# Starting the expert dot products of each layer after the first head's search instead of the second's

**Profile.** How to read it: one execution, slowest core, us unless ns; L and a number is a source line. 1 busy time by engine, 2 the same in 40 slices (tenths; PEclk the granted TensorE clock), 3 DMA queues, 4 the chain that set the end, 5 groups by cost and what they waited for, 6 DMA issues and landing times. The chain is left out here.

```text
span 3332.3 us, 36525 instructions
## 1 busy us (share of the span) xinstructions
PE 2269.1 (68%) x13236; PEld 1188.6 (36%) x13236; DVE 2008.4 (60%) x4963; ACT 891.0 (27%) x2054; POOL 1359.9 (41%) x911
## 2 busy tenths in 40 slices
PE   5999899877755555555555555489887575555555
PEld 2568577675411111111111111258687441111111
DVE  2334811366577787778777776434524667778775
ACT  1212732213222222222222221222632232222221
POOL 1213043424544444444444444134164454444441
PEclk7999999988977677778777777699998787777777
DMA  6812012316899999999999999472133599999996
GB/s 263 316 48 101 14 64 89 127 53 246 328 421 421 421 421 421 421 421 421 421 421 416 421 421 418 156 287 102 38 134 125 203 344 421 421 421 421 421 421 288
DMA packets 140360, 978.02 MB, mean 293 GB/s; under 512 B 18064, under 2 KB 19122, under 8 KB 23700
## 3 DMA queue, kind: packets, MB, share of 16 engines
q0 software_dynamic: 110592, 805.36, 58.7%
q1 hardware_dynamic: 26576, 169.29, 13.6%
q10 hardware_dynamic: 3012, 1.04, 0.1%
HBM read 974.48 MB, written 1.15 MB: 293 GB/s over the span
## 5 line engine op out<-in xcount | busy, mean ns | idle before, releaser
L1697 PE MATMUL ps<-arena 64*64 64x512 f32 x6144 | 1080.8, 836 | 834.2 <-ACT arena L1440 832.9
L1376 POOL DMA_INDIRECT arena<-in_peer_rows,arena x768 | 903.0, 1176 | 1035.7 <-PE ps L1697 933.6
L1584 DVE SCALAR_TENSOR_TENSOR arena<-arena 128x1024 f32<-128x1024 f32 x768 | 942.0, 1235 | 387.7 <-DMA arena<-in_peer_rows,arena 386.5
L1697 PEld LDWEIGHTS ps<-arena 64*64 64x64 f32 x6144 | 251.7, 172 | 1634.9 <-ACT arena L1440 1338.4
L631 POOL TENSOR_TENSOR mixer_w_low<-arena,mixer_w_high 128x2048 fp32r<-128x2048 f32 x66 | 308.7, 4678 | 509.8 <-ACT mixer_w_high L652 509.7
L1440 ACT ACTIVATE arena<-ident,arena 128x64 f32<-128x64 f32 x768 | 225.4, 340 | 417.8 <-DVE arena L1609 416.6
L1469 ACT ACTIVATE arena<-arena 128x2 f32<-128x2 f32 x384 | 78.0, 203 | 943.7 <-DVE arena L1584 943.2
L356 PE MATMUL ps<-mixer_h_high,mixer_w_high 128*128 128x512 f32 (+1 forms) x704 | 151.6, 359 | 30.7 <-PEq L163 20.7
L1609 DVE TENSOR_TENSOR arena<-arena 128x2 f32<-128x2 f32 x384 | 82.1, 214 | 141.5 <-ACT arena L1469 133.7
L652 ACT ACTIVATE mixer_w_high<-arena 128x2048 fp32r<-128x2048 f32 x66 | 125.8, 1907 | 90.9 <-PEq L990 90.9
L356 PE MATMUL ps<-mixer_h_low,mixer_w_high 128*128 128x512 f32 (+1 forms) x704 | 141.6, 344 | 0.0
(11 more groups left out here) (226 smaller groups left out, 3059.5 us busy)
## 6 DMA issues: line engine op xcount, KB each, us to landing
arena<-in_w_in SPq DMA_DIRECT2D x54, 1024.0 KB, 4.9
arena<-in_w_ada SPq DMA_DIRECT2D x48, 1024.0 KB, 8.6
arena<-in_peer_w_q SPq DMA_DIRECT2D x16, 1024.0 KB, 5.1
arena<-in_peer_rows,arena POOLq DMA_INDIRECT x768, 22.5
arena<-in_w_out SPq DMA_DIRECT2D x8, 1024.0 KB, 4.8
arena<-mod SPq DMA_DIRECT2D x12, 512.0 KB, 7.3
arena<-in_na_bias SPq DMA_DIRECT2D x2, 2048.0 KB
arena<-in_w_br_a SPq DMA_DIRECT2D x4, 1024.0 KB, 4.8
```

Source lines behind the costliest of these rows:

```text
L1376: pool.indirect_dma_start(out=rows[buf_of(n)], out_offset=None, in_=table, in_offset=bass.IndirectOffsetOnAxis(ap=idx[:, t % 2, s:s + 1], ...
L1584: dve.scalar_tensor_tensor(out=rows[b][:, 0:D], in0=rows[b][:, 0:D], scalar=1.0, in1=h2[:, t, :], op0=ALU.mult, op1=ALU.mult, accum_out=ac ...
L1697: ins = pe.matmul(acc(t)[side, bank, :], diag[own, n % ND, :], rows[b][own, D + half * 512:D + (half + 1) * 512], start=n % SLOTS == 0, st ...
```

**Starting point.**

- time, median of 3 runs: 3332.07 us (3331.12 to 3340.6)
- the profiled execution: its own time: 3334.13 us
- its span: 3332.3 us
- TensorE matmuls busy: 2269.1 us, 68%
- VectorE busy: 2008.4 us, 60%
- GpSimd busy: 1359.9 us, 41%
- ScalarE busy: 891.0 us, 27%
- gathers (queue q0), share of 16 DMA engines: 58.7%, 805.36 MB

**Reference program.**

```python
def peer(h, w_q, sub_keys, u_tab, v_tab):
    q = (hf @ w_q).reshape(n, PEER_HEADS, 2, PEER_DKEY // 2)          # 8 heads, two halves
    s = jnp.einsum('nhpd,pkd->nhpk', q, sub_keys)
    s_top, i_top = lax.top_k(s, K)                                    # K = 16 of 128 keys
    cand = s_top[:, :, 0, :, None] + s_top[:, :, 1, None, :]
    cand_idx = i_top[:, :, 0, :, None] * PEER_NKEYS + i_top[:, :, 1, None, :]
    best, pos = lax.top_k(cand.reshape(n, PEER_HEADS, K * K), K)
    idx = jnp.take_along_axis(cand_idx.reshape(n, PEER_HEADS, K * K), pos, axis=-1)
    g = softmax_f32(best)
    def chunk(args):                                                  # 128 tokens
        u = jnp.take(u_tab, ic, axis=0)
        a = jax.nn.gelu(jnp.einsum('cd,chkd->chk', hc, u), approximate=False)
        v = jnp.take(v_tab, ic, axis=0)
        return jnp.einsum('chk,chkd->cd', a * gc, v)
```

**Modification.** Only head 0 is searched before the first group. Head 1's seven pieces are put ahead of head 2's, and in the eight groups of head 0 VectorE takes two pieces per group instead of one. ScalarE's Exp for the gates follows: head 0 alone ahead of group 0, head 1 at group 4, head 2 at group 7; before it was heads 0 and 1 ahead of group 0 and head 2 at group 4. Head 3 and those after it are searched where they were. In both layers the same is done.

```diff
@@ ScalarE
             for g in range(NQT * GROUPS):
                 routing(GS * g - 1)
                 routing(GS * g)
-                if g % HG == 4 and g // HG + 2 < N_HEADS:
+                if g == 4:
+                    act.wait_ge(exp_in, 2)
+                    act.activation(gate[:, 0, 1, :], bv[:, 1, :], ACT.Exp).then_inc(exp_out, 1)
+                if g == HG - 1 or g % HG == 4 and g > HG and g // HG + 2 < N_HEADS:
                     H = g // HG + 2
                     act.wait_ge(exp_in, H + 1)
                     act.activation(gate[:, H // PEER_H % 2, H % PEER_H, :], bv[:, H % PEER_H, :], ACT.Exp).then_inc(exp_out, 1)
                 if g == 0:
-                    for H in range(2):
-                        act.wait_ge(exp_in, H + 1)
-                        act.activation(gate[:, 0, H, :], bv[:, H, :], ACT.Exp).then_inc(exp_out, 1)
+                    act.wait_ge(exp_in, 1)
+                    act.activation(gate[:, 0, 0, :], bv[:, 0, :], ACT.Exp).then_inc(exp_out, 1)
@@ VectorE
-            for H in range(2):
-                for _ in experts_of(H):
-                    pass
+            for _ in experts_of(0):
+                pass
             experts, ending = iter(()), iter(())
             for g in range(NQT * GROUPS):
                 H = g // HG
@@
                     experts = experts_of(H + 2) if H + 2 < N_HEADS else iter(())
+                    if g == 0:
+                        experts = chain(experts_of(1), experts)
                     gates(H)
@@
                 for n in range(GS * g, GS * (g + 1)):
                     dot(n)
                 next(experts, None)
+                if g < HG:
+                    next(experts, None)
                 next(ending, None)
```

More of the change, by code:

```diff
@@ L10 @@
 from contextlib import ExitStack
+from itertools import chain
 import numpy as np
```

**Outcome.** The kernel now needs 0.76% more time.

The changed kernel takes 3360.76 us (3357.3 to 3363.04, four runs), the kernel before 3336.0 us in all its runs with it. The ratio is 1.0076, with a 95% interval of 1.0063 to 1.0088: about 25 us more.

What follows compares the result with a forecast made beforehand. TensorE was taken to set the pace at the start of each layer's slots. A start 5 us earlier over both layers, less 3 us given back, made 2 us less: 3330 us, range 3322 to 3336 us.

Steps and rivals of the forecast that it cites:

- the early start: At each layer's start, TensorE's first slot was to come earlier without head 1's search before it, 5 us in all.
- The 2 and 3 us that were forecast for TensorE's first slot: Earlier start of TensorE's first slot: some 2 us in layer 0 and some 3 us in layer 1.
- the landings of the first two gathers: At each layer's start, first rows were estimated to land 4 us after the issue, the second 2.5 us later.
- some of this is given back: In head 0's groups, second search pieces and extra table loads were to cost 3 us over both layers.
- TensorE is busy 9.97 of 10 us: A stretch inside head 0, read as TensorE setting the pace, with the DMA engines at 0.85.
- Table loads: ScalarE loading its Exp and Gelu tables once more in each layer, about 2.6 us, within the 3 us taken back.
- The sentence on the slower side: Longer groups and table loads wholly in TensorE's dot-to-diagonal chain: 4 us more per layer than gained, 3342 us; slower: 0.06.

**Why the prediction was wrong.**

The prediction was 3330 us, in a range of 3322 to 3336 us, with 0.06 for slower by over 0.3%. Measured were 3360.76 us, slower by 0.76%.

**The main cause.** Head 1's search, about 10 us of VectorE work in each layer, was put into the eight groups of head 0, two pieces of search in a group where there had been one, between the two dots of a group and the multiplication by the gate. ScalarE writes its diagonals only after that multiplication, and TensorE waits for them. When both heads were searched before the first dot as before, and the same amount of search work was put into the groups a second time, the kernel took 3365.7 us (ratio 1.0095). So the loss does not need the early start; the work in the groups is enough for all of it. GpSimd's passes, 2.4 us each, that make the low part of the query weights, have a part in it. With the passes cut to 8 of 128 columns (0.45 us) in both kernels, the changed one took 3336.16 us and the one before 3324.32 us: the gap fell from 25 us to 10 to 12 us. So, as near as the noise allows, somewhat more than half of the loss needs the search work together with the long passes, and the rest is search work that stands in the path even without them.

**Right in kind: the early start is worth little.** Most of head 1's 10 us were expected to be lost to waits for gathers. They were, and more: the first dot moved only 1.0 us ahead in layer 0. The 2 and 3 us that were forecast for TensorE's first slot became 1.35 us later in layer 0 and, counted from the first gather, 0.6 us earlier in layer 1. The terms that were mis-sized are the landings of the first two gathers, put at 4 and 6.5 us after the first issue; no row was given for either. The first dot started 7.3 us after the issue in layer 0 and 5.4 us in layer 1, the second 9.7 and 9.55 us. With two pieces behind it that used up the lead. (By the forecast's own terms the second dot of layer 1 would end near 2640.0 and not 2640.5 us, which changes nothing here.)

**The step that failed: "some of this is given back", 3 us in all.** The second pieces were said to run mostly while VectorE waits for a Gelu behind a query. That holds for a group whose Gelu stands behind ScalarE's copy of a query, such as group 1 in layer 0, where VectorE still waited 6.0 us after the pieces. It does not hold for the groups between. There the Gelu is ready within 0.3 to 0.5 us of the second dot, and the gate multiplication waits for the pieces. The trace of the kernel before showed which groups these are: in layer 0 VectorE waited 6.92, 6.94 and 8.38 us for the Gelu in groups 1, 4 and 7, 1.35 us in group 6, 0.72 us in group 3, and not at all in the other three. From the end of group 1's gate multiplication to the end of group 2's, layer 0 took 5.6 us before (2.35 us of it the multiplication itself, held by a pass of GpSimd) and 7.5 us after, and on to the end of group 3's 4.4 and 8.7 us. Over head 0's groups the stretch grew from 61.8 to 72.8 us in layer 0 and from 53.5 to 65.1 us in layer 1: 22.6 us, where 3 us had been put.

**What "TensorE is busy 9.97 of 10 us" did not show.** That was read from 800 to 810 us in the kernel before and taken as the pace of the whole stretch. Over all of head 0's groups TensorE was busy 54.75 of 61.8 us in layer 0 and 40.75 of 53.5 us in layer 1, and it is full only as long as ScalarE feeds it. ScalarE does the diagonals, the query copies and the score copies in one order. When the gate multiplication of group 3 came late, the score copies behind its diagonals came late too, and TensorE stood for 6.14 us; from 800 to 810 us it was busy for 5.09 us in the changed kernel. Its waits in the stretch, the first slot's aside, went from 6.9 to 16.0 us in layer 0 and from 12.7 to 22.4 us in layer 1.

**What was left out: VectorE and GpSimd in each other's way.** In the changed kernel an operation of 0.2 us took 2.64 us at 797.00 and another 2.96 us at 805.37, each until a GpSimd pass of 2.4 us had ended; with the passes cut they took 0.23 and 0.18 us. The Trainium skill states this on its page "SBUF — State Buffer", section "Who interferes with whom": a VectorE instruction with two SBUF inputs, or in a two-port mode, and a GpSimd instruction that reads SBUF exclude each other for a whole instruction. The traces agree on the waiting: the tensor_tensor and the tensor_scalar were held to the end of the pass. The forecast had no term for it. The kernel before was held nearly as long (8.0 against 8.2 us in layer 0, 8.4 against 10.3 us in layer 1), and it gained 0.25% from the cut. But before, group 3's gate multiplication in layer 0 was done 2 us ahead of the pass at 805.34, and the pass held a dot of group 4, which had 6.94 us to spare. The second pieces pushed group 3 behind the pass.

**Table loads.** The additional change of ScalarE's tables between Exp and Gelu in head 0's groups was priced inside the 3 us. Taking it away again gave 3361.35 us, no gain. That small term was not where the time went.

**The sentence on the slower side** had the right mechanism, longer groups in the chain from dot to diagonal, and a wrong size: 4 us a layer over the early start's gain, where 13.4 and 10.5 us were measured. It is also smaller than its own terms. Head 1's search of 10 us lying wholly in the chain, with 2.6 us of table loads and less 2 or 3 us of earlier start, is about 10 us a layer. And 4 us in each of two layers on 3332 us is 3340 us, not 3342 us.

What stays open is how much of the fall from 25 us to 10 to 12 us is the holds alone. The cut shortens GpSimd's own path to its gathers and TensorE's wait for the low parts as well, so that pair of runs bounds the share of the holds and does not measure it by itself. The place of the second piece within a group counts for a part with full passes: moving it behind the gate multiplication gave 3352.04 us, some 8 us better, with intervals that overlap slightly. With cut passes the same move gave 3329.95 against 3336.16 us, and in those two profiled executions it shortened no stretch (65.8 and 54.8 us against 65.3 and 55.1 us); only TensorE's first slot came 2.0 us sooner after the first gather in each layer.

**What to carry to other kernels.**

A pause in one engine's row is free only if what comes after it there does not get later: before filling it, look group by group at what ended the pause, since in the kernel before some groups waited 7 to 8 us and their neighbours between nothing and 1.4 us. A full TensorE does not mean that its feeders have slack, above all where an in-order engine hands it two kinds of work. And when work is moved beside GpSimd passes, the holds that the trace already shows should be laid against the new order: a hold that fell where there was time to spare can come to stand in the path.

**What the runs showed of the hardware.**

VectorE operations of 16 elements a partition can take as long as a whole GpSimd pass: 2.64 and 2.96 us, where the same take 0.2 us otherwise. This is so also where the VectorE record begins first: the hold at 805.37 began 0.57 us before the pass of 805.94 to 808.29 us and ended after it. The operations of the top-8 search (the eight largest, their indices, their replacement) were not held: in the stretches of head 0's groups of both kernels 16 of them overlap a pass, and they took 0.27 to 0.48 us. In the changed kernel:

```profile
829.12 0.42 DVE L1533 FIND_INDEX8 bp_p<-bv_p,arena 128x8 uint32<-128x256 f32 x1
829.15 2.37 POOL L1345 TENSOR_TENSOR w_low_p<-arena,w_high_p 128x1024 fp32r<-128x1024 f32 x1
...
829.77 1.79 DVE L1535 TENSOR_SCALAR bv_p<-bv_p,gsum_p 128x16 f32<-128x16 f32 x1
```

The find of the index ran at its usual 0.42 us beside the pass, and the tensor_scalar behind it was held for 1.79 us, to the pass's end.

TensorE's granted clock fell with its waits: 0.93 over head 0's groups of layer 0 before, 0.86 after. In the changed kernel it was 1.00 (2.4 GHz) from 794.5 to 805.1 us, then TensorE stood for 6.14 us, and from 811.2 to 813.3 us it was 0.50 (1.2 GHz): eight score matmuls took 2.08 us, where eight took 1.16 us before the wait. TensorE's matmuls in that stretch took 56.74 us instead of 54.75 us, though fewer of them were recorded, so the waits brought some 2 us of slower matmuls with them. Behind head 0's groups TensorE was busy 16.6 us longer after the change, at a granted clock of 0.75 to 0.76 instead of 0.76 to 0.77, and that part took no longer: there the DMA engines stood at 0.96 to 0.99 in both kernels.
